# Two buffers for results and gates in the first four tiles, a bias spread by TensorE, and another order at both ends

## What was changed

In the first attention stage tiles 0 and 2 write their result to two banks of their own (`o0`, `o1`), tiles 1 and 3 to `po`; the other uses of that stage are held to four banks. The gate of odd tiles lies in `usg`, that of even ones in `sgB`. In the first gMLP stage the `u` of tiles 1 and 3 lies in `xr[1]`. `b_s` is loaded as one row and spread by a matmul with ones; `ln_b` comes as a column per group. `v0` is loaded in one piece, ahead of tiles 2 and 3. In the last tile q and k go ahead of the output projection of the tile before.

```diff
+def banks_of(uses):
+    last, filled, placed = [-1] * NB, [0] * NB, {}
+    narrow = (uses.index(("bg0", 0)), uses.index(("av0", 0)))
+    for n, (what, t) in enumerate(uses):
+        allowed = range(4) if narrow[0] <= n < narrow[1] else range(NB)
+        bank = {"o0": 4, "o1": 5}.get(what, min(allowed, key=lambda b: last[b]))
...
+    ones = cs[:, 0:128]
+    bsr = usg[0:1, 0:1024]
+    sgB_ = [usg[:, 0:1024] if odd(t) else sgB[:, :] for t in range(ntiles)]
+    ua_ = [xr[1][:, :] if t in (1, 3) else usg[:, 0:1024] for t in range(ntiles)]
+    t1_ = [(vg if t == ntiles - 1 else t2)[:, :].rearrange("p (g t) -> p g t", g=8) for t in range(ntiles)]
...
+    def o_of(t, h):
+        if t in (0, 2):
+            return pb[place[f"o{h // 2}", t][0]][:, (h % 2) * 256:(h % 2 + 1) * 256]
+        return po[:, h * 256:(h + 1) * 256]
... (SyncE)
         load_xn(0)
-        load_xn(1)
         sy.wait_ge(ld_w["k"], 16)
...
+        sy.dma_start(out=lnb[:, :], in_=ln_b[:, :]).then_inc(ld_lnb, 16)
-        sy.dma_start(out=flat(lnbB), in_=ln_b.partition_broadcast(128)).then_inc(ld_lnb, 16)
-        sy.dma_start(out=flat(Qsb), in_=b_s.partition_broadcast(128)).then_inc(ld_bs, 16)
... (TensorE, attend)
-            elif t > 0:
-                te.wait_ge(s_bo, t)
+            elif t == 3:
+                te.wait_ge(s_bo, t - 1)
... (TensorE)
+        def spread_b_s(i):
+            pt = claim("Bs", i)
+            te.matmul(pt[:, :], lhsT=ones[0:1, :], rhs=bsr[:, i * 512:(i + 1) * 512], start=True, stop=True).then_inc(done("Bs", i), 1)
...
         transposed_h(0)
+        spread_b_s(0)
+        low_rank(0)
+        spread_b_s(1)
         transposed_h(1)
         gate(0)
         low_rank(1)
+        by_token("v0", 0)
+        gate(1)
+        by_token("v0", 1)
+        transposed_h(2)
         transposed_h(3)
... (first attention stage)
+            attend(t)
             if t > 0:
                 transposed_bo(t - 1)
-            attend(t)
... (first gMLP stage)
             by_token("av1", t)
+            by_feature("au0", t)
+            by_feature("au1", t)
             spatial(t - 1)
             by_feature("ag0", t - 1)
             by_feature("ag1", t - 1)
-            by_feature("au0", t)
-            by_feature("au1", t)
... (last tile)
-        output(t - 1)
         by_feature("q", t)
         by_feature("k", t)
+        output(t - 1)
         keys_and_scores(t)
... (ScalarE, gelu_u and silu_b)
-                if hh == 0 and t > 0:
-                    se.wait_ge(s_ao, t)
+                elif hh == 0 and t > 1:
+                    se.wait_ge(s_ao, t - 1 if t < G else t)
...
-                    se.wait_ge(s_bo, t)
+                    se.wait_ge(s_bo, t - 1 if t < G else t)
... (VectorE, first attention stage)
-        ve.wait_ge(ld_bs, 16)
+        ve.wait_ge(s_Bs, 2)
         for t in range(G):
+            update_state(t)
             if t in (1, 2):
+                add_constant_part(t - 1)
+            mean_o(t)
             if t > 0:
                 take_boT(t - 1)
-            update_state(t)
             normed_o(t)
... (VectorE, last tile)
+        take_q(t)
+        take_k(t)
+        take_scores(t)
+        mean_y(t - 1)
+        half_gate_sum(0, t)
+        normed_y(t - 1)
+        half_gate_sum(1, t)
... (GpSimd)
         load_weights(("lr",))
+        load_x(1)
+        load_weights(("v0",))
         load_x(2)
         load_x(3)
-        load_weights(("v0", "q"))
+        load_weights(("q",))
```

More of the change, by code:

```diff
@@ L82, in list_of_uses @@
     return uses + [("boT", t), ("y0", t), ("y1", t)]
+def banks_of(uses):
[4 more added lines that the diff above has]
+        bank = {"o0": 4, "o1": 5}.get(what, min(allowed, key=lambda b: last[b]))
+        earlier = last[bank]
+        filled[bank] += 0 if what in ("o0", "o1") else 1
+        placed[what, t] = (bank, filled[bank], uses[earlier] if earlier >= 0 else None)
+        last[bank] = n
+    return placed
 def build_nc(ntiles=NT):
@@ L225, in build_nc @@
     s_o, s_sso, s_mso, s_ro, s_bo, s_boT = sem("o_psum"), sem("sso"), sem("mso"), sem("ro"), sem("bo"), sem("boT")
-    s_al, s_mh, s_yh = sem("aoT_last_halves"), sem("y_last_mean_half"), sem("y_last_halves")
+    s_al1 = sem("aoT_last_half1")
+    s_ones, s_Bs = sem("ones"), sem("b_s_spread")
+    s_al0, s_mh, s_yh = sem("aoT_last_half0"), sem("y_last_mean_half"), sem("y_last_halves")
     s_y, s_ssy, s_msy, s_ry, s_yn, s_out = sem("y_psum"), sem("ssy"), sem("msy"), sem("ry"), sem("yn"), sem("out_tile")
     uses = list_of_uses(ntiles)
-    number = {u: n for n, u in enumerate(uses)}
+    place = banks_of(uses)
     claimed = [0]
     def read_by(what, t):
-        return {"Q": (s_Q, t + 1), "hT": (s_hT, t + 1), "lr": (s_lrx, t + 1), "gl": (s_eg, t + 1),
+        return {"Bs": (s_Bs, t + 1), "o0": (s_bo, t + 1), "o1": (s_bo, t + 1), "Q": (s_Q, t + 1), "hT": (s_hT, t + 1), "lr": (s_lrx, t + 1), "gl": (s_eg, t + 1),
                 "v0": (s_v[0], t + 1), "v1": (s_v[1], t + 1), "boT": (s_boT, t + 1),
@@ L242, in claim @@
     def claim(what, t):
-        n = number[what, t]
-        assert n == claimed[0], (what, t)
+        assert uses[claimed[0]] == (what, t), (what, t)
         claimed[0] += 1
-        if n >= NB:
-            signal, count = read_by(*uses[n - NB])
+        bank, _, earlier = place[what, t]
+        if earlier is not None:
+            signal, count = read_by(*earlier)
             te.wait_ge(signal, count)
-        return pb[n % NB]
+        return pb[bank]
     def done(what, t):
-        return full[number[what, t] % NB]
+        return full[place[what, t][0]]
     def filled(engine, what, t):
-        n = number[what, t]
-        engine.wait_ge(full[n % NB], n // NB + 1)
-        return pb[n % NB]
+        bank, n, _ = place[what, t]
+        engine.wait_ge(full[bank], n)
+        return pb[bank]
+    def o_of(t, h):
+        if t in (0, 2):
+            return pb[place[f"o{h // 2}", t][0]][:, (h % 2) * 256:(h % 2 + 1) * 256]
+        return po[:, h * 256:(h + 1) * 256]
     def wait_x(engine, t):
@@ L298, in sp_program @@
         sy.dma_start(out=pgB[:, :], in_=post_g.partition_broadcast(128)).then_inc(ld_pgB, 16)
-        for t in range(NX):
-            load_xr(t)
+        load_xr(0)
         load_xn(G + 1)
+        sy.wait_ge(s_ao, G)
+        load_xr(1)
         def transpose_hb(t):
@@ L356, in by_token @@
             ins.then_inc(done(what, t), 1)
[L358 to L374, removed]
         def by_feature(what, t):
@@ L439, in attend @@
                 te.wait_ge(s_yn, t)
-            elif t > 0:
-                te.wait_ge(s_bo, t)
+            elif t == 3:
+                te.wait_ge(s_bo, t - 1)
+            if t in (0, 2):
+                claim("o0", t)
+                claim("o1", t)
             for h in range(4):
-                hc = slice(h * 256, (h + 1) * 256)
-                te.matmul(po[:, hc], lhsT=scT_[t][:, h, :], rhs=vb_[t][:, hc], start=(h % 2 == 0), stop=False, skip_group_check=True)
+                te.matmul(o_of(t, h), lhsT=scT_[t][:, h, :], rhs=vb_[t][:, h * 256:(h + 1) * 256], start=(h % 2 == 0), stop=False, skip_group_check=True)
             te.wait_ge(s_Sb, t + 1)
             for h in range(4):
-                ins = te.matmul(po[:, h * 256:(h + 1) * 256], lhsT=qeT_[t][:, h, :], rhs=Sb[:, h, :], start=False, stop=True, skip_group_check=True)
+                ins = te.matmul(o_of(t, h), lhsT=qeT_[t][:, h, :], rhs=Sb[:, h, :], start=False, stop=True, skip_group_check=True)
             ins.then_inc(s_o, 1)
@@ L505, in constant_part @@
                 te.wait_ge(s_wTf, 1)
-                te.wait_ge(ld_lnb, 16)
             pt = claim("Q", i)
[L508 to L511, removed]
+            te.matmul(pt[:, :], lhsT=ones[:, :], rhs=flat(wTf)[:, i * 512:(i + 1) * 512], start=True, stop=True).then_inc(done("Q", i), 1)
+        def spread_b_s(i):
+            if i == 0:
+                te.wait_ge(s_ones, 1)
+                te.wait_ge(ld_bs, 16)
+            pt = claim("Bs", i)
+            te.matmul(pt[:, :], lhsT=ones[0:1, :], rhs=bsr[:, i * 512:(i + 1) * 512], start=True, stop=True).then_inc(done("Bs", i), 1)
         te.wait_ge(s_ident, 1)
         transposed_h(0)
+        spread_b_s(0)
+        low_rank(0)
+        spread_b_s(1)
         transposed_h(1)
-        low_rank(0)
-        transposed_h(2)
         te.wait_ge(s_wa2, 1)
@@ L521, in pe_program @@
         low_rank(1)
+        by_token("v0", 0)
+        gate(1)
+        by_token("v0", 1)
+        transposed_h(2)
         transposed_h(3)
-        gate(1)
-        v0_first_chunks(0)
-        v0_first_chunks(1)
         low_rank(2)
-        v0_first_chunks(2)
+        by_token("v0", 2)
         gate(2)
-        v0_last_chunks(0)
-        v0_last_chunks(1)
-        v0_last_chunks(2)
         low_rank(3)
-        v0_first_chunks(3)
-        v0_last_chunks(3)
+        by_token("v0", 3)
         gate(3)
@@ L577, in pe_program @@
         by_feature("ag1", G - 1)
+        gate(G)
         output(0)
```

(148 more changed lines are left out.)

73 lines of the change are left out of this document (34 added, 39 removed).

## The computation

```
h = rmsnorm(x, pre_g);  z = h @ w_in          # split into u, v, gate (A), q, k, v, gate, low rank (B)
A (gMLP):      a = gelu(u) * (tril(w_s) @ layernorm(gelu(v)) + b_s) * silu(gate_a)   # chunks of 128 tokens
B (attention): log_a = log_sigmoid(lr @ w_a2 + b_a2) / 16
               o = gated linear attention(q, k, v, log_a)     # state carried from chunk to chunk, 4 heads
               b = rmsnorm per head(o) * silu(gate_b)
y = x + rmsnorm(concat(a, b) @ w_out, post_g)
```

## The kernel as it stood

| what | value |
|---|---|
| time, median of 3 runs | 563.7 us (552.73 to 571.82) |
| time of the profiled execution | 554.65 us |
| span of its slowest core (profiled core) | 553.5 us (cores 546.5 to 553.5) |
| TensorE (PE) busy | 509.2 us, 92% |
| VectorE (DVE), ScalarE (ACT), GpSimd (POOL) busy | 283.7, 292.6, 258.4 us |
| share of PE in the chain that ended last | 68% |
| broadcast of `b_s` in that chain | 5% |
| landing of `b_s`, `ln_b` broadcasts | 29.7, 23.3 us |

### Profiler output for the unedited kernel

The page is one execution under the profiler, slowest core; times in us unless marked ns, Lnnn a source line. Parts: engine busy times, 40 slices in busy tenths (PEclk is TensorE's granted clock), DMA queues, the critical chain, the costliest instruction groups (busy, mean ns, idle before and its releaser), DMA issues.

```text
span 553.5 us, 13471 instructions; the slowest of 8 cores (546.5 to 553.5 us)
## 1 busy us (share of the span) xinstructions
PE 509.2 (92%) x5100; PEld 342.3 (62%) x5100; DVE 283.7 (51%) x570; ACT 292.6 (53%) x567; POOL 258.4 (47%) x269
## 2 busy tenths in 40 slices
PE   1699788997989899999999999999999999999895
PEld 1386456776545557676675857676765848576572
DVE  3666176424044265646474746565464647455423
ACT  3474334455462454756556564657565565645461
POOL 5681333433344273535455363725454463636332
PEclk9999989999999999999999999999999999999988
DMA  7999999994042222323223222223222233213011
GB/s 190 164 161 182 167 169 188 168 158 156 1 134 93 100 68 68 96 60 106 59 86 76 61 58 80 74 68 96 59 93 70 88 40 86 59 30 97 0 40 39
DMA packets 42239, 52.43 MB, mean 95 GB/s; under 512 B 31104, under 2 KB 31232, under 8 KB 42176
## 3 DMA queue, kind: packets, MB, share of 16 engines
q1 hardware_dynamic: 36704, 33.18, 21.2%
q0 software_dynamic: 4768, 17.86, 19.8%
q10 hardware_dynamic: 704, 0.53, 0.4%
HBM read 52.77 MB, written 8.39 MB: 111 GB/s over the span
## 4 chain that ended last, share of the span: by engine, by line
PE 68%; DMA 11%; DVE 6%; POOL 6%; issue 4%; ACT 4%; SPq 0%; DVEq 0%; ACTq 0%; POOLq 0%
PE pb L384 22%; PE pb L355 21%; PE po L483 16%; DMA Qsb<-b_s 5%; DMA wi_k<-w_in 4%; POOL usg L1113 1%; POOL edk L1118 1%; DMA wreg<-x 1%; DVE t L923 1%; PE pb L430 1%; PE po L447 1%; PE po L444 1%; PE pb L458 1%; ACT t L724 1%; DVE cs L849 1%
## 5 line engine op out<-in xcount | busy, mean ns | idle before, releaser
L384 PE MATMUL pb<-hT,wi_ag 128*128 128x128 bf16 x1024 | 59.9, 219 | 7.1 <-ACT usg L698 5.4
L355 PE MATMUL pb<-wi_bg,hT 128*128 128x512 bf16 x256 | 61.4, 394 | 2.3 <-DMA wi_bg<-w_in 2.3
L384 PEld LDWEIGHTS pb<-hT,wi_ag 128*128 128x128 bf16 x1024 | 58.1, 98 | 8.3 <-issue 8.0
L384 PE MATMUL pb<-hT,wi_au 128*128 128x128 bf16 x1024 | 60.1, 219 | 0.0
L384 PEld LDWEIGHTS pb<-hT,wi_au 128*128 128x128 bf16 x1024 | 58.1, 98 | 0.5
L355 PE MATMUL pb<-wi_av,hT 128*128 128x512 bf16 x256 | 58.0, 379 | 0.0
L1113 POOL TENSOR_TENSOR usg<-usg,t 128x1024 f32<-128x1024 f32 x15 | 35.4, 2358 | 37.7 <-DVE t L923 35.0
L1127 POOL TENSOR_TENSOR xr<-xr,t 128x1024 f32<-128x1024 f32 x15 | 35.2, 2346 | 37.9 <-DVE t L933 37.9
L1090 POOL TENSOR_TENSOR edk<-cs 128x256 f32<-128x256 f32 (+1 forms) x44 | 41.1, 964 | 24.3 <-DVE cs L849 24.3
L355 PE MATMUL pb<-wi_v,hT 128*128 128x512 bf16 x224 | 51.2, 379 | 0.0
L923 DVE SCALAR_TENSOR_TENSOR t<-pb,lng,Qsb 128x128 f32<-128x128 f32 x128 | 34.6, 343 | 24.1 <-POOL xr L1127 20.3
(11 more groups left out here) (177 smaller groups left out, 947.0 us busy)
## 6 DMA issues: line engine op xcount, KB each, us to landing
xr<-x SPq DMA_DIRECT2D x16, 512.0 KB, 4.0
out<-xr SPq DMA_DIRECT2D x15, 512.0 KB, 2.7
xn<-x SPq DMA_DIRECT2D x12, 512.0 KB, 4.2
wreg<-w_out POOLq DMA_DIRECT2D x2, 2048.0 KB, 29.7
wi_bg<-w_in POOLq DMA_DIRECT2D x2, 1024.0 KB, 39.8
wi_av<-w_in POOLq DMA_DIRECT2D x2, 1024.0 KB, 50.2
wi_au<-w_in POOLq DMA_DIRECT2D x2, 1024.0 KB, 56.4
wi_ag<-w_in POOLq DMA_DIRECT2D x2, 1024.0 KB, 66.8
```

Source lines behind the costliest of these rows:

```text
L355: ins = te.matmul(pt[:, :], lhsT=hT[:, c, :], rhs=wi[what][:, c, :], start=(c == 0), stop=(c == 7))
L384: ins = te.matmul(pt[:, j * 128:(j + 1) * 128], lhsT=wi[what][:, c, j * 128:(j + 1) * 128], rhs=hT[:, c, :], start=(c == 0), stop=(c == 7))
```

## Measured

The edit saved 1.5% of the run time.

The changed kernel takes 544.69 us (median of 4 runs, 543.33 to 565.13), the kernel before 558.22 us (median of 4, 552.14 to 571.82). Since executions in which one die ran disturbed are left out of the comparison, the ratio is not that of the two medians: it is 0.9852, with a 95% interval of 0.9806 to 0.9897. So the kernel is faster by 1.5%, about 8 us, roughly half of the 16.6 us that were forecast.

What follows compares the result with a forecast made beforehand. TensorE was taken to bound the span; its removed waits and slow stretches summed to 18.4 us, with some 2 us expected back as new waits, taking 554.65 us to about 538 us, 8 in 10 between 529 and 549 us.

Steps and rivals of the forecast that it cites:

- a gain of over 2%: Whole kernel: faster by over 2%, chance 0.83; within 2%, 0.14; slower by over 2%, 0.03.
- The attention stage: First attention stage: two result banks let the next tile's attention precede the previous norm, removing 4.6 us of waits.
- 1.0 us of slow matmuls behind them: First attention stage: 16 gate matmuls at the lower clock, 4.63 us, were to take 3.62 us, saving 1.0 us.
- The wait for the gate weights: Before the first gates: without the two broadcasts, 1 MB less shares the transfers, weights land earlier, saving 2.3 us.
- The start: Start: two small b_s matmuls go where TensorE waits for x anyway; x of tiles 2 and 3 comes behind v0.
- some 2 us back as new waits: Some 2 us of the sum return where earlier TensorE meets weights not landed or VectorE's longer chain.
- The first gMLP stage: First gMLP stage: waits for the silu, behind a gelu that waited for its one u buffer, go, saving 5.4 us.
- The last tile: Last tile: keys wait, 2.8 us, goes under the output projection; 16 gate matmuls fall from 5.93 to 3.62 us, 2.3 us.

## Afterwards

### Why the prediction was half right

Forecast were 538 us and a gain of 16.6 us; the kernel takes 544.7 us, within the range of 529 to 549 us, and gains about 8 us (ratio 0.9852), so that a gain of over 2% was not reached. The largest part of the gain is owed to the second u buffer and the orders that go with it: with one u buffer and the old orders of the first gMLP stage alone put back, the kernel took 552.8 us, the time of before (ratio 0.9998), and that stage took 6.4 us more on the mean of the eight cores (54.7 us in place of 48.2). The last tile won 4.3 us and the first projections 2.8 us on that mean; about 4 us of this went again in the start and in the attention stage. The gain in the projections was not forecast, so that part of it is luck.

**The main cause of the shortfall is a wait that the change itself made.** With the bank rule changed so that the gate matmuls of the first attention stage do not take the bank of the constant part, and nothing else, the kernel took 538.7 us in place of 544.7, and the stage 25.1 to 25.5 us on the eight cores in place of 29.5 to 33.9. In the changed kernel the two result banks leave four banks to gates, constant part, state and transposes. The gates of tiles 2 and 3 then got the bank of the constant part, and waited 1.99 and 2.28 us until VectorE, behind norm and state update, had added it; behind the second wait 16 gate matmuls took 5.30 us and not 3.61.

The Trainium skill, Perfetto Trace Analysis, section Optimization Strategy, says that the same gap repeating on the engine that should be saturated can mean that SBUF or PSUM is short for the next tile. By that rule the trace agrees: the gap stood at the same matmul of tiles 2 and 3, 2.0 and 2.3 us, and fell to 0.2 and 0.4 us when another bank was given. No bank was added for this; another of the same four was enough.

**The attention stage.** Forecast was that two result banks let the next tile's attention go ahead of the norm and so save 4.6 us of waits, and 1.0 us of slow matmuls behind them; with the wait for the gate weights, which lies in the same stage, that makes 7.9 us. This step failed: the stage won 1.8 us on the slowest core and lost 2.0 us on the mean of the eight. The waits for the normed result did fall, from 4.6 to 1.0 us, but 4.3 us of bank waits took their place, and the slow matmuls moved to the next tile. The four banks left were not counted as a cost. The terms were also read from the core whose stage was the longest of the eight, 31.3 us where the mean was 28.9; even with the bank rule mended the mean falls by no more than 3.7 us.

Nor was the second result needed: with one result, all six banks for the rest and the old order of the stage, the kernel took 538.7 us as well, with waits of 2.5 us for the normed result. Of the 4.6 us of before the first wait, 3.1 us, had begun with VectorE standing 10.4 us for the broadcast of `b_s`; the other, 1.5 us, stood two tiles later. With `b_s` early and one result the longest such wait is 1.4 us. So the gain was given to the wrong one of two causes that the trace showed. That the early `b_s` brought it is argued from these rows, as no run put the broadcast back alone.

**The wait for the gate weights, 2.3 us.** It is gone, but PE also arrived 3.1 us later (first gates at 59.64 us, not 56.50), so that the attention of tile 0 began at 63.09 us, not 62.45, and nothing was won there. That both blocks do land earlier is shown by the kernel with the low rank copy moved forward: its gates started at 56.36 us and found both there. The landing times agree (median from issue to landing, 39.8 us before):

```profile
wi_bg<-w_in POOLq DMA_DIRECT2D x2, 1024.0 KB, 33.0
```

The second block, though issued at 23.7 us and not at 17.8, landed near 54.7 us and not 60.5. But the wait had stood at this size on one core alone (0.5 us on one other, none on six), so its removal was worth little to the others.

**The start.** Forecast was that added work goes where TensorE waits anyway, with some 2 us back as new waits. Lost were 3.1 us up to the first gates (1.9 us on the mean of the eight cores), through a cause that was not named: the changed ScalarE order has two exponentials, which wait 2.3 us for GpSimd, ahead of the low rank copy of tile 3 (before, one, which did not wait), and TensorE waits 3.4 us for that copy (1.5 to 3.4 us over the cores). With the copy ahead of them the gates started 3.3 us earlier, and the time stayed at 543.5 us, as a wait for GpSimd's scaled state and slow gates gave it back. With the bank rule mended, moving the copy took the time from 538.7 to 537.3 us; the intervals overlap, so of the 3.3 us some 1.3 reach the end at best.

**The first gMLP stage, 5.4 us.** The mechanism was right: the waits for the silu behind a gelu that waited for its buffer are gone, and with one buffer put back they were 6.2 us again. The net of the stage is 6.4 us on the mean of the eight cores and 3.9 us on the slowest (5.4 less 1.5 us of matmuls that moved out of it), since the last tile of the stage has a new wait of 1.9 us for the norm of v, and 64 matmuls behind it took 5.36 us in place of 3.74.

**The last tile, 5.1 us forecast, 5.2 measured.** The size was right by luck, as the reason was wrong. With the output projection alone put back ahead of q and k the last tile still took 45.2 us (45.0 changed, 50.2 before), and on the mean of the eight cores 45.4 us (44.6 and 48.9). Before, VectorE made the keys after the mean of the projection, for which it waited 2.44 us (VectorE's timeline of the kernel before):

```profile
521.78 0.15 DVE L929 TENSOR_SCALAR stat<-stat 128x1 f32<-128x1 f32 x1 [2.44 <-ACT t L724]
...
522.89 0.68 DVE L863 TENSOR_TENSOR keT<-pb,edk 128x512 bf16<-128x512 f32 x1
```

After, the keys are made at 515.05 us and the mean at 517.66 (the same of the kernel after):

```profile
515.05 0.68 DVE L888 TENSOR_TENSOR keT<-pb,edk 128x512 bf16<-128x512 f32 x1
...
517.66 0.15 DVE L969 TENSOR_SCALAR stat<-stat 128x1 f32<-128x1 f32 x1
```

So TensorE's order brought little of it, 0.8 of 4.3 us on the mean; VectorE's order, with the rest of the last tile's edits, remains. VectorE's order was not tried by itself, so its share is argued from these rows.

**Not forecast: the projections of tiles 0 to 3.** They won 2.9 us. The waits there fell from 4.0 us before (1.7 for `normed_y`, 1.1 and 1.0 for the gate sum and the scores of tile 4, 0.2 other) to 1.5. No run took this part alone, so which of the orders did it is open.

### What to carry to other kernels

A second buffer in PSUM is paid for with the banks that the rest has left: follow which use hands its bank to which, and where in the reader's line that read stands, before counting the removed wait as won. When a wait has two causes in a row, the earlier one may be the whole of it; here the second result was unnecessary, most likely because of the early `b_s`. A gain at the start is worth only what the next fixed event, here the scaled state behind the load of `w_s`, lets through. And a wait that is read from the slowest core may stand on that core alone: a look at the other cores of the same execution, here 27.1 to 31.3 us for one stage, tells before it is counted.

### What was not expected of the hardware

The same short idle of TensorE costs a different amount from core to core and from kernel to kernel. On the slowest core of the changed kernel 1.99 us of idle were followed by gate matmuls at full clock, and 2.28 us by slow ones (busy times in the columns PE, PEld, DVE, ACT, POOL; then the granted clock, the DMA share and GB/s):

```profile
73.70:77.20 3.50, 3.44 (x16) 1.69 (x17) 2.57 (x6) 0.60 (x1) 1.94 (x4) 1.00 1.06 179
...
82.20:85.00 2.80, 2.73 (x7) 1.04 (x8) 1.89 (x4) 0.00 (x0) 1.94 (x4) 0.53 1.02 178
```

A clock of 0.53 is nearly the lower of the two levels, 1.2 GHz against 2.4. Behind the same 1.99 us of idle the gates of tile 2 took 3.61 us here, 5.30 us with the low rank copy moved and 6.49 us with one u buffer. The edits need not be what does this: in the one execution of the changed kernel they took 3.61 us on two cores and 5.30 us on four behind this same idle, and with one u buffer 3.61 to 6.52 us, core by core. So differences of 2 to 3 us between two kernels that both keep such waits are not to be read as effects of the edit; with the bank rule mended the stage's granted clock was 1.00 throughout.
